# A two-block sequence model on one core: first filter taps made in the projection stage, another order in the delta rule's last turn, the last query rows rotated on GpSimd

### What is the reference?

```python
...
def _hyena_group(u, conv_w, conv_b, w1, b1, w2, b2, w3, b3, freq, wout, skip, norm_w):
...
    kspec = _hyena_filter_spectrum(l, w1, b1, w2, b2, w3, b3, freq, wout)
    skip = skip.astype(f32)
    zz = v
    for o, gate in enumerate((x1, x2)):
        zz = gate * (_fft_conv(zz, kspec[:, o]) + skip[o] * zz)
    return _rmsnorm(zz, norm_w).astype(u.dtype)
...
    sol = lax.linalg.triangular_solve(a_mat, rhs, left_side=True, lower=True, unit_diagonal=True)
    u, w = sol[..., :dv], sol[..., dv:]
...
    def step(state, inp):
        q_i, k_i, u_i, w_i, attn_i, gl_i = inp
        v_new = u_i - jnp.einsum("bhcd,bhde->bhce", w_i, state)
        o_i = (jnp.einsum("bhcd,bhde->bhce", q_i, state) + jnp.einsum("bhcs,bhse->bhce", attn_i, v_new))
        state = (state * jnp.exp(gl_i)[..., None, None] + jnp.einsum("bhcd,bhce->bhde", k_i, v_new))
        return state, o_i
...
def axial_gqa_attention(h, w_qkv, q_gain, k_gain, w_o):
...
    q = rmsnorm(q, q_gain)
    k = rmsnorm(k, k_gain)
    cos, sin = axial_rope_tables(s)
    q = apply_axial_rope(q, cos, sin) * (HEAD_DIM ** -0.5)
    k = apply_axial_rope(k, cos, sin)
...
        scores = jnp.einsum('bkgqd,bksd->bkgqs', q_blk, kt).astype(jnp.float32)
        p = jax.nn.softmax(scores, axis=-1).astype(vt.dtype)
        return jnp.einsum('bkgqs,bksd->bkgqd', p, vt)
...
```

### Which lines change?

Projection and `hyena`: `mixer_in` loads the skip row, makes the tap weights (VectorE) and multiplies tap 0 (TensorE) after its last transposes; `hyena` begins with the transposes in another order and banks, goes on with taps 1 to 7, and places two banks and two waits of the spectra and the first way back differently. `delta_rule`: the root of the Hyena norm, its refinement and the scaling of its rows move from the last turn to the one before; in the last turn some of the pieces beside the chain go behind the link of the chain that they stood ahead of. Attention: GpSimd normalizes and rotates query rows 8 to 11, VectorE does no such turn in the loop over heads, ScalarE copies their high parts at heads 3 to 6, and half of one projection product goes ahead of the loop.

```diff
--- before.py
+++ after.py
...
@@ -1251,6 +1252,8 @@
                             .then_inc(S.sem("weighed"), 1)
                 turn(0)
+                pe.wait_ge(S.sem("raw_out"), 2)
+                rows(2, 3, 0, 0, 2)
                 for i in range(LAST):
                     if i + 1 < A_HEADS:
                         turn(i + 1)
@@ -1263,9 +1266,7 @@
                             for t in pair:
                                 scores(i, t)
                         if i == 0:
-                            if half == 0:
-                                pe.wait_ge(S.sem("raw_out"), 2)
-                            rows(2, 3, half)
+                            rows(2, 3, half, 0 if half else 2)
                         if half == 0 and 0 <= i - 1 < A_HEADS:
                             turn_c(i - 1)
                         for heads, st in weighed_then(i, half):
...
-                    ring.split_act(act, nc, S, 1, c + 1)
                     if c == 1:
                         move_keys(A_KV)
+                    ring.split_act(act, nc, S, 1, c + 1)
                     row_hi(n)
                     row_hi(n + 1)
                     row_roots(2 * c + 1)
+                    if c == 1:
+                        row_square(8)
                     row_hi(n + 2)
                     if c == 1:
-                        row_square(8)
                         row_square(9)
                     row_hi(n + 3)
...
                                 row_roots(4)
-                            if i == 1:
-                                row_hi(8)
-                            if i == 2:
-                                row_hi(9)
-                            if i == 4:
+                            if i == 3:
+                                act.wait_ge(S.sem("row_out"), 10)
                                 row_roots(5)
-                            if i == 5:
-                                row_hi(10)
-                            if i == 6:
-                                row_hi(11)
+                            if i in (3, 4, 5, 6):
+                                row_hi(i + 5)
                             if i in (A_HEADS, A_HEADS + 1):
                                 slot = i - A_HEADS
...
+                def row_turn(n):
+                    t = n % TT
+                    def in_heads(ap):
+                        return ap.rearrange("p (k d) -> p k d", d=A_DIM)
+                    def half_of(ap, which):
+                        return ap.rearrange("p (a f n) -> p a f n", f=2, n=16)[:, :, which, :]
+                    pool.wait_ge(S.sem("row_scaled"), 1 if n < 10 else 2)
+                    pool.wait_ge(S.sem("raw_out"), t + 1)
+                    pool.wait_ge(S.sem("row_out"), n)
+                    steps.then_wait(nc.gpsimd.tensor_tensor(in_heads(nrm), in_heads(raw[:, t, :]),
+                                                            over_heads(stat[:, 3, n % 2, 0:8], A_DIM), ALU.mult))
+                    nc.gpsimd.tensor_tensor(in_heads(t1), in_heads(nrm), for_heads(table[:, 0, 0, t, :], 8), ALU.mult)
+                    for f in range(2):
+                        sin = half_of(table[:, 0, 1, t, :], f)
+                        last = nc.gpsimd.tensor_tensor(
+                            half_of(t2[:, :], f).rearrange("p (h a) n -> p h a n", a=2),
+                            half_of(nrm[:, :], 1 - f).rearrange("p (h a) n -> p h a n", a=2),
+                            sin.unsqueeze(1).broadcast_to([P, 8, 2, 16]), ALU.mult)
+                    steps.then_wait(last)
+                    pool.wait_ge(S.sem("row_lo"), n - 1)
+                    nc.gpsimd.tensor_tensor(r[:, n % 2, :], t1[:, :], t2[:, :], ALU.add).then_inc(S.sem("row_out"), 1)
+                for n in range(2 * TT):
+                    row_lo(n)
+                pool.wait_ge(S.sem("rows1"), 3 * TT)
+                pool.wait_ge(S.sem("row_lo"), 2 * TT)
+                nc.gpsimd.memset(k_c[A_DIM:A_DIM + 2, :, :].bitcast(F32), 1.0).then_inc(S.sem("k_copied"), 1)
+                pool.wait_ge(S.sem("k_copied"), 1)
+                nc.gpsimd.tensor_copy(k_c[0:A_DIM, :, :], k_l[0:A_DIM, :, :]).then_inc(S.sem("k_copied"), 1)
+                pool.wait_ge(S.sem("k_copied"), 2)
+                row_turn(8)
+                row_turn(9)
+                row_lo(8)
+                row_turn(10)
+                row_lo(9)
+                row_turn(11)
+                row_lo(10)
+                row_lo(11)
             @S.block.vector
             def _(dve):
@@ -1467,20 +1501,21 @@
                         last = nc.vector.tensor_scalar(stat[:, 3, j, 0:heads], stat[:, 3, j, 0:heads],
                                                        m.rinv[:, first + j:first + j + 1], 1.0 if c == 0 else -scale,
                                                        ALU.mult, ALU.mult)
-                    steps.then_wait(last)
+                    if c < 2:
+                        steps.then_wait(last)
+                    else:
+                        last.then_inc(S.sem("row_scaled"), 1)
...
                     if i == 0:
                         row_scales(4)
-                        row_turn(8)
-                    if i == 1:
-                        row_turn(9)
-                    if i == 2:
-                        row_sum(10)
+                    if i in (1, 2):
+                        row_sum(9 + i)
                     if i == 3:
-                        row_sum(11)
-                    if i == 4:
                         row_scales(5)
-                        row_turn(10)
-                    if i == 5:
-                        row_turn(11)
                     if i in (A_HEADS, A_HEADS + 1):
                         out_early.split_dve(dve, S, i - A_HEADS)
...
+            sp.wait_ge(S.sem("ba_turned"), 1)
+            sp.dma_start(ba_t[0:1, :], io["hy_skip"][L][:, 0:HY]).then_inc(S.sem("skip_loaded"), 16)
             w, fade = taps
...
+            pe.wait_ge(S.sem("w_ready"), 1)
+            pe.wait_ge(S.sem("skip_loaded"), 16)
+            first_tap(nc, m, hid, taps[0], ba_t[0:1, :])
         @S.block.scalar
...
-            def taps(n):
+            def tap_weights():
+                w = taps[0]
+                dve.wait_ge(S.sem("taps_loaded"), 64)
+                steps.then_wait(nc.vector.tensor_tensor(w[HID:P, 0, :], w[HID:P, 0, :], w[HID:P, 1, :], ALU.mult))
+                nc.vector.tensor_scalar(w[HID:P, 1, :], w[HID:P, 0, :], -1.0, None, ALU.mult).then_inc(S.sem("w_ready"), 1)
+            def conv_taps(n):
...
             nc.vector.memset(hid[HID:P, 0:1], 0.0)
             for n in range(28):
                 turn, slot, j = n // 4, n // 2 % 2, n % 2
+                if n == 27:
+                    conv_taps(26)
+                    tap_weights()
                 dve.wait_ge(S.sem(f"w_used{slot}" if j else f"tile_done{slot}"), turn + 1)
                 dst = z_t[:, n - 12, :] if 12 <= n < 16 else raw[:, n % 2, :]
                 if n >= 2:
@@ -2286,8 +2328,8 @@
                     reduce(SINES.index(n))
                 if n == 20:
                     values.dve_last(steps)
-                if n:
-                    taps(n - 1)
+                if 0 < n < 27:
+                    conv_taps(n - 1)
                 if n == 20:
                     dve.wait_ge(S.sem("qkv_out"), 12)
...
@@ -2484,6 +2526,21 @@
     return v
+def tap_bank(m, n, i):
+    return m.bank[i if n == 0 else 6 - 2 * (n % 2) + i]
+def first_tap(nc, m, hid, w, skip):
+    for i in range(2):
+        out = tap_bank(m, 0, i)[:, :]
+        nc.tensor.matmul(out, hid[:, 0:P], w[:, i, 0:HY], start=True, stop=False)
+        nc.tensor.matmul(out, m.ident[0:1, :], skip, start=False, stop=True)
+TURNED = (4, 5, 8, 9, 6, 7, 10, 11)
 def hyena(nc, m, io, L, hy_t, fold, hid, taps_from, turn0):
...
@@ -2526,7 +2583,10 @@
         def lag_bank(n, odd):
-            return m.bank[(4 if n == 7 else 0) + 2 * (n % 2) + odd]
+            return m.bank[(2 if n == 6 else 6 if n == 7 else 2 * (n % 2)) + odd]
+        def turned_bank(i):
+            return m.bank[2 + i % 6]
         @S.block.sync
...
+                    pe.wait_ge(S.sem("rows_out"), i - 5)
                 for c in range(HYT):
                     if n % TT < 2:
                         src = hy_t[:, n // TT * HYT + c, n % TT * P:(n % TT + 1) * P]
                     else:
                         src = gates_back[:, (n // TT - 1) * HYT + c, (n % TT - 2) * P:(n % TT - 1) * P]
-                    last = nc.tensor.transpose(m.bank[n % 8][:, c * P:(c + 1) * P], src, m.ident[:, :])
+                    last = nc.tensor.transpose(turned_bank(i)[:, c * P:(c + 1) * P], src, m.ident[:, :])
                 last.then_inc(S.sem("rows_turned"), 1)
             def taps(n):
...
-            for n in range(TT, 3 * TT):
-                if n == 6:
+            pe.sem_inc(S.sem("taps"), 1)
+            for i in range(2 * TT):
+                if i == 4:
                     pe.wait_ge(S.sem("turned_back"), 1)
```

(101 more changed lines are left out.)

### Where does the old version spend its time?

One profiled execution on the slowest core, in us unless ns is written; L12 is line 12 of the kernel. 1 busy time (PEld: TensorE's weight loads), 2 busy tenths in 40 slices (PEclk: granted clock), 3 DMA queues, 4 the chain that ended last, 5 costly groups with the idle time before them and its releaser, 6 DMA issues. The chain is left out here.

```text
span 3848.3 us, 49892 instructions
## 1 busy us (share of the span) xinstructions
PE 3762.6 (98%) x19294; PEld 3097.2 (80%) x19294; DVE 2497.4 (65%) x3319; ACT 1466.3 (38%) x2079; POOL 336.3 (9%) x212
## 2 busy tenths in 40 slices
PE   9999999999999999999999999999999999999998
PEld 7988864988988898786498898874888888888887
DVE  7665766657674776575765776576767763467763
ACT  4342431444342433242244334257243432344431
POOL 2310000001320241000000141020000000000000
PEclk9999999999999999999999999999999999999999
DMA  3223220002323222322001222220332222322222
GB/s 136 98 93 106 82 88 1 1 23 110 104 87 104 99 98 92 111 85 70 1 1 45 101 96 96 90 75 18 111 109 98 98 85 82 119 99 97 91 90 82
DMA packets 52735, 314.82 MB, mean 82 GB/s; under 512 B 6638, under 2 KB 7472, under 8 KB 24436
## 3 DMA queue, kind: packets, MB, share of 16 engines
q1 hardware_dynamic: 52596, 312.94, 23.2%
HBM read 308.65 MB, written 2.10 MB: 81 GB/s over the span
## 5 line engine op out<-in xcount | busy, mean ns | idle before, releaser
L145 PE MATMUL bank<-hidden_hi,w_hi 128*128 128x512 f32 (+1 forms) x2400 | 908.5, 379 | 7.3 <-PEq L87 6.4
L146 PE MATMUL bank<-hidden_lo,w_hi 128*128 128x512 f32 (+1 forms) x2400 | 905.2, 377 | 0.0
L147 PE MATMUL bank<-hidden_hi,w_lo 128*128 128x512 f32 (+1 forms) x2400 | 904.7, 377 | 0.0
L285 DVE TENSOR_TENSOR w_lo<-w_raw,w_hi 128x2048 fp32r<-128x2048 f32 (+1 forms) x238 | 481.1, 2021 | 353.1 <-ACT w_hi L280 352.5
L280 ACT ACTIVATE w_hi<-w_raw 128x2048 fp32r<-128x2048 f32 (+1 forms) x238 | 403.4, 1695 | 577.1 <-PE bank L147 526.1
L145 PEld LDWEIGHTS bank<-hidden_hi,w_hi 128*128 128x128 f32 x2400 | 452.4, 189 | 104.1 <-issue 17.9
L147 PEld LDWEIGHTS bank<-hidden_hi,w_lo 128*128 128x128 f32 x2400 | 452.4, 189 | 83.3
L146 PEld LDWEIGHTS bank<-hidden_lo,w_hi 128*128 128x128 f32 x2400 | 452.5, 189 | 82.4 <-issue 0.2
L146 PE MATMUL bank<-ffn_act_lo,w_hi 128*128 128x512 f32 x704 | 273.9, 389 | 0.0
L145 PE MATMUL bank<-ffn_act_hi,w_hi 128*128 128x512 f32 x704 | 273.9, 389 | 0.0
L147 PE MATMUL bank<-ffn_act_hi,w_lo 128*128 128x512 f32 x704 | 273.9, 389 | 0.0
(11 more groups left out here) (525 smaller groups left out, 7168.7 us busy)
## 6 DMA issues: line engine op xcount, KB each, us to landing
w_raw<-in_w_gu SPq DMA_DIRECT2D x131, 1024.0 KB, 4.7
w_raw<-in_w_down SPq DMA_DIRECT2D x96, 704.0 KB, 4.0
w_raw<-in_w_in SPq DMA_DIRECT2D x28, 1024.0 KB, 4.7
w_raw<-in_w_xattn SPq DMA_DIRECT2D x24, 1024.0 KB, 4.7
w_raw<-in_w_out SPq DMA_DIRECT2D x8, 1024.0 KB, 6.8
w_raw<-in_w_xattn_o SPq DMA_DIRECT2D x8, 1024.0 KB, 4.8
hyena_dft<-in_c_dft SPq DMA_DIRECT2D x6, 1024.0 KB, 7.1
w_raw<-in_w_qkv SPq DMA_DIRECT2D x6, 1024.0 KB, 4.8
```

The lines of the kernel that those rows point to most:

```text
L145: nc.tensor.matmul(out, w_hi, x_hi, start=start, stop=False)
L146: nc.tensor.matmul(out, w_hi, x_lo, start=False, stop=False)
L147: return nc.tensor.matmul(out, w_lo, x_hi, start=False, stop=stop)
L285: nc.vector.tensor_tensor(self.lo[:, slot, 0:width], self.raw[:, slot, 0:width], self.hi[:, slot, 0:width].bitcast(F32), ALU.subtract)\
```

### How long did it take before?

| | |
|---|---|
| time, median of 3 runs | 3850.01 us (3847.35 to 3850.41) |
| the profiled execution | 3850.65 us, span 3848.3 us |
| mean granted TensorE clock | 0.992 |
| PE (TensorE matmul) busy | 3762.6 us, 98% of the span |
| DVE (VectorE) busy | 2497.4 us, 65% |
| ACT (ScalarE) busy | 1466.3 us, 38% |
| POOL (GpSimd) busy | 336.3 us, 9% |

### What was expected?

The prediction took TensorE, busy for 98% of the span, to bound the kernel. Delta rule 9, hyena 7 and attention 5 us sum to 21 us less, giving 3830 us, range 3818 to 3843.

### Faster or slower?

Change in run time: -1.0%.

The changed kernel takes 3810.06 us (median of 4 runs, 3806.97 to 3814.06) beside 3849.00 us for the kernel before: ratio 0.9897, 95% interval 0.9885 to 0.9909, so 39 us less. The profiled execution took 3809.97 us.

The account below looks back on a forecast made before the run.

Parts of the forecast that it names:

- the three terms of the sum: Delta rule 9 us, projection and hyena 7 us, attention 5 us, together 21 us less.
- perhaps 2 more: Hyena: about 2 us in all from the other waits moved in the spectra, besides 5 from tap 0.
- The step on the barrier: Hyena's entry: tap 0 fills TensorE's 3.27 us idle time, the barrier opens 1.6 us later, 2.6 us a layer left.
- the quarter taken off: Delta rule: 9 us counted of nearly 12, as the turn before must take the root with its table load.
- The three waits of 2.0, 2.3 and 1.6 us: Delta rule's last turn: TensorE's waits per layer for ScalarE's copies, Hyena rows' low parts and VectorE's sums, behind the moved pieces.
- The fear of contention: Attention: GpSimd's use of memory may stretch VectorE's work, one of two reasons for counting 5 us.
- only its idle time can be taken away: Whole kernel: TensorE is busy for 98% of the span, so all three parts aim at its idle time.
- The way to a slower kernel: Attention: GpSimd's passes take two to three times the subtraction, head 8's rows come 25 us late, about 3864 us; slower 0.05.

### Why was the prediction right in direction and too small?

The forecast was 3830 us, within 3818 to 3843, and faster. It is faster, by 39 us and not by the 21 of its sum. The direction and the three places were right. What failed are two of the three terms of the sum, both too small by 5 us, and the clock, which had no term.

| part | forecast | found, at full clock, by the traces | with this part alone, median (by the ratio, interval) |
|---|---|---|---|
| projection and hyena, two layers | 7 | 12 | 16.5 (14, 9 to 18) |
| delta rule, two layers | 9 | 14 | 16.4 (14, 9 to 19) |
| attention | 5 | 5 | 9.6 (8, 4 to 12) |
| clock | none | | about 4 to 8 |

- **Main cause, shown: idle time of TensorE taken away in all three places.** It fell from 85.7 to 55.4 us. The parts changed one at a time give 42.5 us by their medians and 35.4 by their ratios, on either side of the measured 39. No sign of one part paying for another shows.
- **Hyena: the wrong step is "perhaps 2 more" for all that is not tap 0.** The step on the barrier was right: tap 0, four products of 1.05 us, was to run in the 3.27 us in which TensorE sat idle ahead of hyena, less what the barrier then opens later. It is 4.2 us, of which the later barrier takes back 1.3; 2.6 us a layer were forecast and 2.9 found. But the moved waits of the spectra (the products behind the taps) gave 2.0 us a layer, 4 in all: a wait of 1.84 us stood in the trace and was counted at half. The new order of the transposes gave 1.1 us a layer and was not counted at all. At full clock that is 6.0 us a layer, 12 in all. With tap 0 put back into hyena and all the rest of this part kept, the kernel was 6.4 us faster than before (interval 3 to 10), as 3.1 us a layer says.
- **Delta rule: the wrong step is the quarter taken off.** The three waits of 2.0, 2.3 and 1.6 us were right; 3 of nearly 12 us were then taken off because the turn before has to take the root and its table load. That turn is 43.69 us, as it was (43.70). Shorter waits beside the three fell too: TensorE's waits in layer 0's last turn went from 6.7 us to 0.6. So the last turn gained 7.05 us a layer, 14 in all.
- **Attention: right as far as the runs tell, 5 us forecast and 6.7 found by the traces, of which some 1.7 is a shorter stretch of low clock.** VectorE's row turns had held back c_col, the small column (logarithms minus least scores) that TensorE then turns; the 7.0 us of waits for it are 0.5. A row turn on GpSimd took 5.1 us where 6.5 had been counted. From the first turn to the last rows it was 35 us where 31 had been counted, 10 of them idle, and TensorE waited nowhere for these rows. The fear of contention was of the right kind and small: c_col's subtraction takes 0.63 to 0.73 us beside GpSimd's row turns and 0.15 or 0.16 otherwise, and TensorE waited 0.5 us for it in one head.
- **No term for the clock: the wrong step is "only its idle time can be taken away".** TensorE's busy time fell too, by 10 us with the same work. One minus the granted clock, summed over the trace, was 29.7 us before and 21.9 after. It belongs to the changed kernel: its eight runs lie at 0.993 to 0.995, mean 0.9944, the 34 runs of before timed beside the variants at 0.990 to 0.994, mean 0.9918. What this is worth in time is known only roughly. The three parts at full clock, 31 us, leave 8 of the 39. Before's own runs, 3852.6 us on average at 0.990 (four runs) and 3845.5 at 0.994 (two) in the first set of 17, put 0.0026 at 4.6 us; 3 us are then left open. Nor does a single idle time explain the clock. With the 3 us of idle time ahead of hyena filled by products that nobody reads, the low stretches at hyena's entry vanished in both layers, each hyena was 2.5 us shorter, and the kernel still took 3851.7 us beside 3851.2, with low stretches in other places. Why the clock is higher with the whole change stays open.
- **The way to a slower kernel did not come.** It needed GpSimd's broadcast and strided passes at two to three times the 1.27 us of its plain subtraction; the passes over a whole tile took 1.04 to 1.28, the two strided halves together 1.42.

Section 3.1 of the Trainium skill's page "GPSIMD Engine Reference" puts an addition of two float32 inputs, 2048 elements wide, on GpSimd at 1.96 times VectorE's time. The trace agrees roughly for the multiplication by the table, 512 wide: 1.28 us against 0.69, 1.86 times. The section "SBUF: two separate sides" of the Trainium skill's page "SBUF — State Buffer" says that a VectorE operation with two inputs in SBUF and a GpSimd operation that reads SBUF exclude each other for a whole instruction. The trace agrees for c_col's subtraction, as above; VectorE's reductions out of PSUM stayed at 0.68 us.

### What carries over to other kernels?

Where the engine that bounds the kernel is 98% busy, list its idle times one by one and give each moved piece the whole wait that it stood behind; take something off only where the trace shows no slack at the new place. A piece moved one turn earlier cost nothing here, and GpSimd, half as fast, could take the row turns because it was idle and their rows were not yet wanted. Keep clock and waits apart: a local gain at a low-clock stretch can be lost again elsewhere, as it was with the filled idle time, so judge it by the time and the mean granted clock of several runs.

### What was not expected of the hardware?

The granted clock falls in short stretches whose places differ between kernels that run the same code there. With the projection's and hyena's part alone it fell at hyena's entry in layer 0 while TensorE was busy, ahead of its pause of 0.56 us, and was low in two stretches between 544 and 568 us (0.50 to 0.93 in five of six slices of 4 us); with the whole change the same work and the same pause left it at 1.00.

At the delta rule's entry in layer 0 TensorE pauses 1.86 us before and after the change. Before, the clock stayed at 1.00:

```profile
666.18 2.02 PE L2864 MATMUL bank<-mix_qkv_t 128*128 128x128 f32 x16 [1.86 <-PEq L98]
```

After, it fell behind the pause:

```profile
657.18 2.84 PE L2927 MATMUL bank<-mix_qkv_t 128*128 128x128 f32 x16 [1.86 <-PEq L98]
```

One minus the granted clock comes to 1.7 us there, but the time lost is 0.6: up to the product of delta_x and delta_near it is 7.29 us before and 7.89 after, as the slower products use up a wait of 1.25 us for VectorE. The fall follows the code ahead of it. It stands at this entry in layer 0 of all four traces of kernels with the new order of hyena's transposes (two of the changed kernel, the projection's and hyena's part alone, and that part with tap 0 back in hyena), in layer 1 of three of them, and in none of the four traces with the old order. A stretch in the projection of layer 1, at 1660 us in the trace of before, is in all five traces of kernels with tap 0 in hyena and in none of the three with tap 0 in the projection. The reason is not known.
